# Convolution over 31 taps: three taps moved to VectorE, the rest set between the halves of a TensorE unit

## What was changed

Of the 31 taps, the three oldest are now multiplied and added by VectorE directly, as whole tiles of 128 partitions. The other 28 stay on TensorE, in 7 steps. Seven of the eight parts move from behind unit 2k+4 to between the two halves of that unit; the first stays behind unit 4. ScalarE copies three phases out of PSUM, one into the tile and two into a new buffer, in 12 copies per part instead of 4. VectorE adds the fourth phase from PSUM band by band and the two copied ones as whole tiles, so 3 direct taps, 4 band additions and 2 tile additions stand where 12 band additions stood. The squares and sums of the layer norm keep their arithmetic and move to other places in the engines' order.

```diff
@@ -56,12 +56,13 @@
 
 FILL = {1: 0, 2: 1, 3: 2, 5: 3, 6: 4, 7: 5, 8: 6}
 TAP_PHASES = 4
-TAP_STEPS = 8
+TAP_STEPS = 7
+DIRECT = CK - TAP_PHASES * TAP_STEPS
 HEAD = TAP_PHASES * (TAP_STEPS - 1)
 GPW = S + HEAD
-CONV_AFTER = {2 * k + 4: k for k in range(KT)}
+CONV_WITHIN = {2 * k + 4: k for k in range(1, KT)}
 SHIFT_AFTER = 8
-SQUARES_AT = {11: (0, 1), 13: (2, 3), 15: (4,), 17: (5,), 19: (6, 7)}
+SQUARES_AT = {10: (0, 1), 12: (2, 3), 14: (4,), 16: (5,), 18: (6,), 19: (7,)}
 SUMS_AFTER = 20
 REST_BANK = [4, 5, 4, 5, 6, 7, 4, 5]
 RET_GAP = [21, 22, 23, 24]
@@ -255,6 +256,7 @@
         LSQ = at("ln_sq", [P, 2, S], F32, A3 + 33728)
         GT3 = at("gate3", [P, KT, S], F32, A3 + 57344)
         TW = at("tap_w", [P, 4, 2, TAP_STEPS, P], F32R, AR + 16384)
+        PH = at("conv_phases", [P, 2, S], F32, AR + 45056)
         ABUF = at("a_buf", [P, 4, S], F32, A3 + 41920)
         CT = at("c_t", [P, 2, S], F32, A3 + 50112)
         REST = at("x_by_token", [P, NB, D], F32, A3)
@@ -595,8 +596,9 @@
                     taps = (DCWH, DCWL)[part]
                     w = TW0[:, part, :, :] if k == 0 else TW[:, k % 4, part, :, :]
                     nc.gpsimd.tensor_tensor(w.rearrange("p j (q c) -> p (j q) c", c=32),
-                                            EYE32[:, :].unsqueeze(1).broadcast_to([P, 32, 32]),
-                                            f32(taps[:, :, k]).unsqueeze(2).broadcast_to([P, 32, 32]), MUL) \
+                                            EYE32[:, :].unsqueeze(1).broadcast_to([P, CK - DIRECT, 32]),
+                                            f32(taps[:, :, k]).unsqueeze(2).broadcast_to([P, CK - DIRECT, 32]),
+                                            MUL) \
                         .then_inc(tapw_ready, 1)
 
             def add_square(i):
@@ -1093,12 +1095,18 @@
                 act.wait_ge(bank_free, m7(n) + 1)
                 nc.scalar.activation(GT3[:, n - 16, :], GT3[:, n - 16, :], ACT.Silu).then_inc(gate_done, 1)
 
-            def last_phase(k):
+            def later_phases(k):
 
                 act.wait_ge(cv_filled, k + 1)
                 for r in range(4):
                     nc.scalar.activation(CV[32 * r:32 * r + 32, k, :], PS[96:128, 4 + r, :], ACT.Copy) \
                         .then_inc(cv_copied, 1)
+                if k > 0:
+                    act.wait_ge(tile_whole, k)
+                for r in range(4):
+                    for q in (2, 1):
+                        nc.scalar.activation(PH[32 * r:32 * r + 32, q - 1, :], PS[32 * q:32 * q + 32, 4 + r, :],
+                                             ACT.Copy).then_inc(cv_copied, 1)
 
             def ln_square(k):
 
@@ -1122,6 +1130,8 @@
                 u = U7 + n
                 if n >= 3:
                     split_hi(2 * u + 3)
+                if n == 5:
+                    later_phases(0)
                 if n == 3:
                     stat(5)
                     gated(0)
@@ -1132,10 +1142,10 @@
                         gate_silu(n - 1)
                 if n >= 2:
                     split_hi(2 * u + 4)
-                if n in CONV_AFTER:
-                    last_phase(CONV_AFTER[n])
                 for k in SQUARES_AT.get(n, ()):
                     ln_square(k)
+                if n in CONV_WITHIN:
+                    later_phases(CONV_WITHIN[n])
                 if n == 21:
                     table(LN_EXP_SET)
                     act.wait_ge(var_ready, 1)
...
@@ -1734,38 +1744,51 @@
                 if k >= 2:
                     dve.wait_ge(g_hi, k - 1)
                     dve.wait_ge(g_lo, k - 1)
+                    dve.wait_ge(direct_added, k - 1)
                 v.tensor_tensor(GLU[:, k % 2, :], ABUF[:, 2 * k % 4, :], ABUF[:, (2 * k + 1) % 4, :], MUL) \
...
+            def add_direct(k):
+
+                dve.wait_ge(cv_copied, 12 * k + 4)
+                for i in range(DIRECT):
+                    by = CK - 1 - i
+                    y = CV[:, k, by:S]
+                    ins = v.scalar_tensor_tensor(out=y, in0=GLU[:, k % 2, 0:S - by], scalar=DCW[:, i, k:k + 1], in1=y,
+                                                 op0=MUL, op1=ADD)
+                    if i < DIRECT - 1:
+                        step(ins)
+                    else:
+                        ins.then_inc(direct_added, 1)
+
             def add_phases(k):
 
-                first = steps[0]
-                for q in (2, 1, 0):
+                late_by = TAP_PHASES - 1
+                dve.wait_ge(direct_added, k + 1)
+                for r in range(4):
+                    dve.wait_ge(cv_copied, 12 * k + 4 + 2 * r + 2)
+                    y = CV[32 * r:32 * r + 32, k, late_by:S]
+                    v.tensor_tensor(y, PS[0:32, 4 + r, 0:S - late_by], y, ADD).then_inc(cv_ready, 1)
+                dve.wait_ge(cv_ready, 4 * k + 4)
+                for q in (2, 1):
                     late_by = TAP_PHASES - 1 - q
-                    for r in range(4):
-                        if q == 2:
-                            dve.wait_ge(cv_copied, 4 * k + r + 1)
-                        else:
-                            dve.wait_ge(dchain, steps[0] - 3)
-                        y = CV[32 * r:32 * r + 32, k, late_by:S]
-                        ins = v.tensor_tensor(y, PS[32 * q:32 * q + 32, 4 + r, 0:S - late_by], y, ADD)
-                        if q == 0 and r == 3:
-                            ins.then_inc(cv_ready, 1)
-                        else:
-                            ins.then_inc(dchain, 1)
-                            steps[0] += 1
+                    y = CV[:, k, late_by:S]
+                    ins = v.tensor_tensor(y, PH[:, q - 1, 0:S - late_by], y, ADD)
+                    if q == 2:
+                        step(ins)
+                    else:
+                        ins.then_inc(tile_whole, 1)
 
             def center(k):
 
-                dve.wait_ge(dchain, steps[0])
-                dve.wait_ge(cv_ready, k + 1)
+                dve.wait_ge(tile_whole, k + 1)
                 v.scalar_tensor_tensor(out=CV[:, k, :], in0=CV[:, k, :], scalar=vec("dw_b", k), in1=MEAN,
                                        op0=ADD, op1=SUB).then_inc(centered, 1)
 
@@ -1817,40 +1840,43 @@
                 operand_lo(48 + k, CV[:, k, :], XB[:, k, 1, :], XB[:, k, 0, :])
 
             for n in range(24):
+                if n == SHIFT_AFTER + 1:
+                    dve.wait_ge(shift_filled, 1)
+                    v.tensor_scalar(MEAN, PS[:, (M7 + SHIFT_AFTER + 1) % 4, :], 1.0 / (2 * P), None, MUL) \
+                        .then_inc(bank_free, 1)
+                    dve.wait_ge(bank_free, M7 + SHIFT_AFTER + 2)
+                k = 0 if n == 5 else CONV_WITHIN.get(n)
+                if k is not None:
+                    add_direct(k)
                 evict(n)
+                if k is not None:
+                    add_phases(k)
                 if n < 16 and n % 2 == 1:
                     glu(n // 2)
-                if n in CONV_AFTER:
-                    k = CONV_AFTER[n]
-                    add_phases(k)
-                    if k == 0:
-                        dve.wait_ge(cv_ready, 1)
-                        step(v.tensor_scalar(ACC[:, :], CV[:, 0, :], vec("dw_b", 0), None, ADD))
-                    elif k == 1:
-                        dve.wait_ge(cv_ready, 2)
-                        v.scalar_tensor_tensor(out=ACC[:, :], in0=CV[:, 1, :], scalar=vec("dw_b", 1),
-                                               in1=ACC[:, :], op0=ADD, op1=ADD).then_inc(shift_sum, 1)
-                    elif k == 2:
-                        dve.wait_ge(shift_filled, 1)
-                        v.tensor_scalar(MEAN, PS[:, (M7 + SHIFT_AFTER + 1) % 4, :], 1.0 / (2 * P), None, MUL) \
-                            .then_inc(bank_free, 1)
-                        dve.wait_ge(bank_free, M7 + SHIFT_AFTER + 2)
-                        for c in range(3):
-                            center(c)
-                        add_centered(1)
-                        add_centered(2)
+                if k == 0:
+                    dve.wait_ge(tile_whole, 1)
+                    step(v.tensor_scalar(ACC[:, :], CV[:, 0, :], vec("dw_b", 0), None, ADD))
+                elif k == 1:
+                    dve.wait_ge(tile_whole, 2)
+                    v.scalar_tensor_tensor(out=ACC[:, :], in0=CV[:, 1, :], scalar=vec("dw_b", 1),
+                                           in1=ACC[:, :], op0=ADD, op1=ADD).then_inc(shift_sum, 1)
+                elif n == SHIFT_AFTER + 1:
+                    for c in range(3):
+                        center(c)
+                    add_centered(1)
+                    add_centered(2)
+                elif k is not None and k >= 3:
+                    center(k)
+                    add_centered(k)
+                    if k == 3:
+                        add_ln_square(1)
+                    elif k == 4:
+                        add_ln_square(2)
+                        add_ln_square(3)
                     else:
```

(46 more changed lines are left out.)

## The computation

```python
CONV_K = 31
def odd_mixer(h, w_in, dw_w, dw_b, ln_g, ln_b, w_out):
    proj = h @ w_in                                   # [512, 1024] @ [1024, 3072]
    a, b, gate = jnp.split(proj, [CONV_WIDTH, 2 * CONV_WIDTH], axis=-1)
    glu = a * jax.nn.sigmoid(b)
    conv = lax.conv_general_dilated(
        glu, dw_w.astype(glu.dtype), window_strides=(1,), padding=[(CONV_K - 1, 0)],
        dimension_numbers=('NWC', 'WIO', 'NWC'), feature_group_count=CONV_WIDTH)
    cf = conv.astype(jnp.float32) + dw_b.astype(jnp.float32)
    mu = jnp.mean(cf, axis=-1, keepdims=True)
    var = jnp.mean(jnp.square(cf - mu), axis=-1, keepdims=True)
    cn = (cf - mu) * lax.rsqrt(var + EPS) * ln_g.astype(jnp.float32) + ln_b.astype(jnp.float32)
    y = jax.nn.silu(cn).astype(h.dtype) * jax.nn.silu(gate)
    return y @ w_out
```

## The kernel as it stood

| what | value |
|---|---|
| median of 3 runs | 1102.69 us (1102.63 to 1103.09) |
| the profiled execution, timed by itself | 1104.48 us |
| its span in the profile | 1102.6 us |
| TensorE matmuls, busy | 1087.8 us, 99% of the span |
| VectorE busy | 669.3 us, 61% |
| ScalarE busy | 463.9 us, 42% |
| GpSimd busy | 501.0 us, 45% |
| granted TensorE clock, whole span | 0.999 of full speed |
| TensorE's share of the chain that ended last | 87% |
| convolution matmuls (L2455), share of that chain | 4% |

### One profiled run, no edit

The page is one execution under the profiler, slowest core; times in us unless marked ns, Lnnn a source line. Parts: engine busy times, 40 slices in busy tenths (PEclk is TensorE's granted clock), DMA queues, the critical chain, the costliest instruction groups (busy, mean ns, idle before and its releaser), DMA issues.

```text
span 1102.6 us, 16181 instructions
## 1 busy us (share of the span) xinstructions
PE 1087.8 (99%) x5898; PEld 876.4 (79%) x5898; DVE 669.3 (61%) x967; ACT 463.9 (42%) x805; POOL 501.0 (45%) x375
## 2 busy tenths in 40 slices
PE   8999999999999999999999999999999999999997
PEld 7786878788788888888888888877778778888786
DVE  5875886416656666666641222558754757986863
ACT  6436422254744333333333334345464543243663
POOL 4446342122555444444454445433347686632451
PEclk9999999999999999999999999999999999999999
DMA  9952532151222323232322325322115222212222
GB/s 244 136 88 50 64 79 39 58 132 41 77 95 97 115 76 114 76 114 76 114 77 95 105 81 149 114 77 78 39 53 138 56 78 78 77 40 78 77 77 77
DMA packets 101722, 97.29 MB, mean 88 GB/s; under 512 B 4896, under 2 KB 95776, under 8 KB 101280
## 3 DMA queue, kind: packets, MB, share of 16 engines
q1 hardware_dynamic: 101232, 95.71, 31.7%
q10 hardware_dynamic: 432, 0.79, 0.2%
HBM read 94.38 MB, written 2.10 MB: 88 GB/s over the span
## 4 chain that ended last, share of the span: by engine, by line
PE 87%; DVE 7%; ACT 3%; issue 1%; DMA 1%; POOL 1%; SPq 0%; POOLq 0%; DVEq 0%; ACTq 0%
PE ps L1914 25%; PE ps L1916 24%; PE ps L1915 24%; PE ps L2455 4%; PE ps L2118 1%; DVE x_a L1226 1%; DMA raw<-in_w_in 1%; DVE conv L1758 1%; PE ps L2390 1%; PE ps L2401 1%; PE ps L2284 1%; DVE tt L1338 1%; ACT x_a L672 1%; PE ps L2378 1%; POOL w_lo L534 1%
## 5 line engine op out<-in xcount | busy, mean ns | idle before, releaser
L534 POOL TENSOR_TENSOR w_lo<-raw,w_hi 128x512 fp32r<-128x512 f32 (+1 forms) x330 | 447.1, 1365 | 569.5 <-ACT w_hi L655 558.7
L655 ACT ACTIVATE w_hi<-raw 128x512 fp32r<-128x512 f32 (+1 forms) x330 | 201.2, 620 | 254.5 <-PE ps L1916 238.3
L1914 PE MATMUL ps<-x_a,w_hi 128*128 128x512 f32 x624 | 252.2, 404 | 5.8 <-POOL w_lo L534 3.1
L1916 PE MATMUL ps<-x_a,w_lo 128*128 128x512 f32 x624 | 243.5, 390 | 0.0
L1915 PE MATMUL ps<-x_a,w_hi 128*128 128x512 f32 x624 | 243.4, 390 | 0.0
L1914 PE MATMUL ps<-x_b,w_hi 128*128 128x512 f32 x416 | 162.6, 391 | 0.0
L1916 PE MATMUL ps<-x_b,w_lo 128*128 128x512 f32 x416 | 161.9, 389 | 0.0
L1915 PE MATMUL ps<-x_b,w_hi 128*128 128x512 f32 x416 | 161.9, 389 | 0.0
L1914 PEld LDWEIGHTS ps<-x_a,w_hi 128*128 128x128 f32 x624 | 117.2, 188 | 41.0 <-issue 10.6
L1916 PEld LDWEIGHTS ps<-x_a,w_lo 128*128 128x128 f32 x624 | 117.2, 188 | 25.0
L1915 PEld LDWEIGHTS ps<-x_a,w_hi 128*128 128x128 f32 x624 | 117.3, 188 | 24.6 <-issue 2.2
(11 more groups left out here) (348 smaller groups left out, 1520.0 us busy)
## 6 DMA issues: line engine op xcount, KB each, us to landing
raw<-in_w_up SPq DMA_DIRECT2D x44, 512.0 KB, 4.0
raw<-in_w_in SPq DMA_DIRECT2D x31, 512.0 KB, 7.9
raw<-in_c_w_in SPq DMA_DIRECT2D x24, 512.0 KB, 4.7
raw<-in_a_w_in SPq DMA_DIRECT2D x18, 512.0 KB, 4.2
raw<-in_w_down SPq DMA_DIRECT2D x16, 512.0 KB, 4.2
raw<-in_w_out SPq DMA_DIRECT2D x8, 512.0 KB, 4.0
raw<-in_c_w_out SPq DMA_DIRECT2D x8, 512.0 KB, 4.1
raw<-in_w_down SPq DMA_DIRECT2D x8, 384.0 KB, 3.3
```

Of the source, the lines that this page charges most:

```text
L534: nc.gpsimd.tensor_tensor(ring_half(WL, n), raw_half(n), f32(ring_half(WH, n)), SUB) \
L655: nc.scalar.activation(ring_half(WH, n), raw_half(n), ACT.Copy).then_inc(w_hi, 1)
L1914: mm(out, w_hi_, x_hi_, start=first, stop=False)
L1916: return mm(out, w_lo_, x_hi_, start=False, stop=last)
```

## On the chip

Change in run time: +1.4%.

The changed kernel takes 1118.73 us (1117.64 to 1118.97, 4 runs) against 1102.80 us; the ratio is 1.0143, 95% interval 1.0131 to 1.0154. It is 15.9 us slower where 1096.8 us was forecast. Its profiled execution took 1118.67 us and spans 1116.5 us.

The account below looks back on a forecast made before the run. The prediction took TensorE to set the time in the convolution stage. From 1102.69 us it subtracted 5.6 us for removed matmuls and 0.3 us for a wait, giving 1096.8 us, range 1095.8 to 1099.2.

Parts of the forecast that it names:

- The matmuls removed: TensorE in the convolution stage: one of eight steps per part goes, 0.70 us a part, 5.6 us in all.
- The wait before the layer norm's sums: Near the stage's end TensorE waits 0.3 us for VectorE; the last part stands half a unit earlier, so this goes.
- The additions "lie off the chain": ScalarE's and VectorE's added work between parts: banks free 9.2 us after a part's end, within 11.1 us, costing nothing.
- Weight splits "hold no matmul up": ScalarE between parts: splits for the halves in between are made before the part, so its longer block delays no matmul.
- The distance before part 1: TensorE between parts: 11.1 us from one part's end to the next, with no exception made for this one.
- The way to slower that was named: ScalarE's copies stretch from 592 ns to 1.0 us: 1.6 us over before seven parts, 1108 us; any slowdown had chance 0.04.

## Review

### Why the prediction was wrong

**The main cause.** The change lengthened a loop between ScalarE and VectorE that runs from one convolution part to the next, past TensorE: from the copies of one part to those of the next it took 17.2 to 22.0 us from part 3 on, where TensorE's matmuls from one part's start to the next need 16.2 us. With all work kept, but VectorE evicting the next unit and making its gated tile before it centres and sums, and ScalarE squaring behind its copies, the kernel took 1101.4 us instead of 1118.7 us.

**The matmuls removed: right.** The sum took 5.6 us for one step of eight in eight parts. With seven steps and nothing else of the change, the stage was 5.5 us shorter in the trace. The kernel took 1098.8 us against 1102.8 us, a gain of 2.8 to 5.5 us.

**The wait before the layer norm's sums: wrong.** The 0.3 us that TensorE waited there were to go, because the last part stands half a unit earlier. They became 0.8 and 1.2 us; with the order changed 0.7 us were left.

**The additions "lie off the chain": wrong, and this is the step that failed.** The prediction added up, from a part's end, the first four of ScalarE's 12 copies (2.4 us), the three direct taps, an eviction and four band additions, found 9.2 us, with all 12 copies (7.1 us) done by then, and compared this with the 11.1 us from one part's end to the next part's start. So it put the added work at nothing. Each term was near what the trace shows or above it (copies 590 ns, bands 675 ns; direct taps 0.72 to 0.90 us on average against 1.14 us). But the sum began at the part's end, as if both engines were free there. They were before the change: at seven of eight parts ScalarE's first copy came 0.05 us behind the part's end. After it, the first copy was 1.1 us late at part 1, 4.8 us at part 3 and 8.6 us at part 4. A delay of 8.6 us and 7.4 us of copies are more than the 11.1 us, whatever the rest is. The work had to be followed around to the same instruction of the next turn; a sum that begins with both engines free can't see what one turn hands on to the next.

**Why the loop is that long.** It closes through program order, not through data. ScalarE's copies stand behind the gate or sigmoid of the unit just evicted, a weight split and a square; that function needs VectorE's eviction, and that stood behind the centring and the sums of the last part. The copies put 4.9 us into it. Leaving most of this copying out (16 of 512 columns) gave 1105.7 us. The other large term is the rate of VectorE's operations with both inputs in SBUF: 1.6 to 1.7 us on average for the whole-tile additions, of which the fastest took 0.69 us, because GpSimd's weight splits fall in the same time. They meet at parts 2 to 5 for one reason: ScalarE makes three high halves in a row when it comes out of its copies (from 980.46 us at part 4), which releases GpSimd's three splits (981.17), just when VectorE begins its tile additions (981.18). With GpSimd's splits cut to an eighth of their columns the additions took 1.0 us, the copies stayed at 590 ns, and the kernel took 1098.6 us. The loop exceeds the matmuls by 1 to 6 us a turn. Of the 12.2 us that TensorE waited before parts, cutting GpSimd's splits left 1.3 us and changing the order left 2.1 us. Shortening only the copies left 6.6 us, since a turn in which GpSimd makes tap weights still took 19.2 us. So no one of the terms is the cause by itself; what has to come down is their sum around the loop.

**The whole-tile additions had no term at all.** The prediction priced slow SBUF operations only for the direct taps, with 1.14 us, the mean of the centring before. The tile additions, centring and sums were taken to be behind the point where the banks come free, and so harmless. They delay the next eviction, and by it the next copies.

The Trainium skill bears on this in "SBUF — State Buffer" (Who interferes with whom): a VectorE instruction with two SBUF inputs contends with a GpSimd instruction that reads SBUF, and one with at most one SBUF input, outside the two-port modes, doesn't. The trace agrees: 1686 ns for SBUF with SBUF, 675 ns for PSUM with SBUF, in the same stretch. By that rule the change puts two tile additions and three direct taps, which GpSimd can slow, where eight of twelve band additions stood, which it can't.

**Weight splits "hold no matmul up": right only while ScalarE is on time.** In the changed kernel TensorE waited 2.1 us in all for low halves, 0.8 us before. With parts 1 to 7 put behind their units again and all else of the change kept, the kernel took 1119.8 us, and the wait showed as 14.3 us for the weights' low halves. Behind which instruction the wait shows depends on where the part stands; its size hardly does.

**The distance before part 1.** It was taken as that of all others. Part 0 stays behind its unit and part 1 stands within its own, which leaves half a unit less between them. TensorE waits 2.1 us there, in the changed kernel and in the reordered one, and not at all with the parts put behind their units.

**The clock.** The prediction had none. The granted clock was 0.50 (1.2 GHz) from 980 to 984 us, behind a wait of 4.7 us, and the next part took 7.0 us instead of 5.1 us. The change cost 20.8 us in its stage beyond what the removed matmuls gave: 15.2 us are waits of TensorE, 4.5 us are matmuls that ran slower at the half clock, and 1.1 us are not put down to anything.

**The way to slower that was named** (copies stretched to 1.0 us beside VectorE's reads of the same banks, 1108 us) did not occur: they took 590 ns. The kernel came out about 11 us slower than even this way gave.

### What to carry to other kernels

When an engine off the critical path gets more work per turn, follow its waits around until they come back to the same instruction one turn later, through both engines' program order, and compare the loop's length with the bottleneck's turn; a sum from one event to the next deadline assumes that the engine starts on time. The idle time of ScalarE before its first copy, 16.3 us over eight parts, was the reserve that the change spent. If such a loop is too long, look first at what stands ahead in program order without need: here moving the centring, the sums and the squares behind the next unit's work gave back 17.3 us with the same instructions. And an addition moved from PSUM to SBUF is priced beside what GpSimd does at that moment.

### What the runs showed of the hardware

- VectorE's addition of two SBUF tiles took 0.69 us with GpSimd idle, mostly 1.65 to 1.83 us beside GpSimd's weight splits and up to 2.14 us beside its tap weights (a few took 0.8 to 1.4 us); additions with one input in PSUM took 0.67 to 0.69 us throughout. GpSimd slowed as well: three splits back to back took 4.69 us beside them, 1.56 us each, where one by itself took 1.32 us.
- ScalarE's copy of 32 partitions and 512 columns from PSUM took 0.59 us; with 16 columns eight of them took 1.57 us, 0.20 us each.
- A wait of 2.1 us before part 1 brought the clock down in one kernel (the granted clock was 0.57 from 908 to 912 us and the part took 6.6 us) and not in another with the same wait (1.00, 5.1 us).
